# Pooling input of a hybrid decoder step: own and preceding tokens projected together, with the score maxima spread anew

## The chip, the cores and the metric

The kernel runs on the 8 cores of one Trainium2 chip. All cores run one program on different data: each has 256 of the 2048 prompt tokens as its own queries and one of 8 decoding samples. A core has TensorE (PE), VectorE (DVE), ScalarE (ACT), GpSimd (POOL) and SyncE (SP, which issues most DMAs); they run in order, each by itself, and meet at semaphores. The metric is the device time of the slowest core, in microseconds (us).

## The reference

One decoder layer. All in float32:

```python
h = rmsnorm(x, norm_w) * (1 + scale) + shift
z = h @ w_in                   # q latent | kv latent | rotary key | attention gate | pool input u | pool gate
...                            # multi-head latent attention, prompt (causal) and sample (paged cache)
u_ext = concatenate([prev, u], axis=1)
cs = cumsum(u_ext, axis=1)     # cs0: with a zero row in front
for g, w in enumerate((2, 4, 8, 16)):          # 128 channels each
    wsum = cs0[:, PREV + 1:PREV + 1 + t] - cs0[:, PREV + 1 - w:PREV + 1 - w + t]
    outs.append(wsum / minimum(pos + 1, w) - u)
y = (einsum(outs, w_pool) + b_pool) * pool_scale
mixed = concatenate([att * silu(g_att), y * silu(g_pool)])
x = x + gate * (mixed @ w_out); y = rmsnorm(x, final_norm_w)
```

Group g of the pool input so needs `u` of the token itself and of the 1, 3, 7 or 15 tokens ahead of it.

## The kernel before

A core owns 16 tokens out of each of the 16 blocks of 128: `OWN` = 256 columns, and with the sample (twice) `T` = 258. For the pooling it also has the 16 tokens in front of each of these stretches, the halo, another 256 columns. `x_own` holds both. Products of float32 numbers are made of a high and a low part: `mm3` (L168 to L172) issues three matmuls, high by high, high by low and low by high, so a projection of 128 output channels over 1024 inputs is 24 matmuls.

The program has hand-written lists of items, `QUERIES`, `MIDDLE` and `LAST`; every engine walks the same list and does its own share of each item. `QUERIES` projects the queries and splits the halo; in `MIDDLE` stand, in this order, `uo` and `uh` for each of four groups (pool input of own and of halo tokens, from `h_hi`/`h_lo` and `halo_hi`/`halo_lo`), `ga` (attention gate), `gp` (pool gate) and `y` (the pooling's linear map). Between them stand 40 items `max` (`maxima`, L1555: scores of a unit of 128 keys by up to 512 query columns into one of two banks; DVE folds them into `macc`, L1126 and L1130), four behind each `uo` and `uh` and two behind each `ga`, and one item at a time of the sample's attention (`s_new`, `s_piece`, `s_score`, `s_turn` and so on). `s_piece` (L1584) turns a piece of the cache into bank 5, and ACT copies it out (L768). Behind `gp` stands `mt` (L1660), which needs all maxima; behind `y` stands `mr`.

Projections use two banks in turn (`ring`). ACT copies `uo` and `uh` into `u_ext` (L779 to L783). POOL sums windows of `u_ext` (`windows`, L591) and DVE finishes them in `pooling` (L1099) at item `ga`; windows of a group wait for the pooling of the group before.

Weights come by SP (`load_w`, L507) into three raw slots. ACT makes `w_hi` (L731) once the projection two entries back is done (`SPLIT_AFTER`, `LAST_USE`), then DVE makes `w_lo` (L1049), or POOL for the four `u` entries (L599). DVE holds the split behind a `uh` back until the last maximum of its run.

Ahead of `MIDDLE`: ACT makes `h_hi` (`own_high`, L684) and DVE `h_lo` (`own_low`, L1030 and L1035), chunk by chunk, while the last key tiles run on PE (the last sum is L1410). In `QUERIES`, two chunks of the halo are split behind each `nope` item: `halo_high` (ACT, L690) and `halo_low` (DVE, L1040); `qn_lo` (L1075) of the same item frees the projection's bank. `halo_hi` and `halo_lo` lie where the key weights `wk_*` lay, so `halo_high` waits for all key tiles (`xs_used`).

Of the kernel before, what the change touches and what calls it, by code (L numbers as in the profile page):

```python
# [35 lines left out]
TH = 2 * OWN  # L36
H = 8
# [103 lines left out]
ON_RING = {"q", "q_sum", "nope", "rope", "abs", "vt", "uo", "uh", "ga", "gp", "y", "gate_turn", "mt", "mr", "fin", "uv", "out"}  # L141
# [3 lines left out]
LAST_USE.update({("uh", g): f"u{g}" for g in range(NG)})  # L145
# [29 lines left out]
def build(nc, t, o):  # L175
# [134 lines left out]
    k = Map(nc, halo_at, w_at)  # L310
# [171 lines left out]
    with block:  # L482
        @block.sync
        def _(sp):
# [60 lines left out]
            for e in range(5, len(ENTRIES)):  # L545
                if ENTRIES[e] == "out1":

                    for g in range(NG):
                        emptied(sp, ("uo", g))
# [16 lines left out]
        def _(pool):  # L566
# [9 lines left out]
            def windows(g, step):  # L576

                emptied(pool, ("uo", g))
                emptied(pool, ("uh", g))

                pool.wait_ge(tab2_in, 80)
                pool.tensor_tensor(u_ext[:, g, 0, 0:CH], u_ext[:, g, 0, 0:CH], halo_keep[:], ALU.mult).then_inc(u_masked, 1)
# [46 lines left out]
            for item in QUERIES + MIDDLE:  # L629
                if item in SPLIT_AFTER and SPLITS[SPLIT_AFTER[item]] in POOL_SPLITS:  # L630
                    split_low(SPLIT_AFTER[item])
                if item[0] == "uh":
# [15 lines left out]
        def _(act):  # L648
# [30 lines left out]
            def own_high():  # L679

                act.activation(h_hi[:, :, OWN:], bh[:, :, 1:2].broadcast_to([P, KC, 2]), ACT.Copy).then_inc(h_hi_ready, 1)
                for c in range(KC):
                    act.wait_ge(xo_scaled, c + 1)
                    act.activation(h_hi[:, c, 0:OWN], xo[:, c, 0:OWN], ACT.Identity, bias=coef_b[:, c, 0:1]).then_inc(h_hi_ready, 1)  # L684
# [85 lines left out]
            def middle_item(item):  # L770
# [155 lines left out]
        def _(dve):  # L926
# [101 lines left out]
            def own_low():  # L1028
                dve.wait_ge(h_hi_ready, 1)
                dve.tensor_tensor(h_lo[:, :, OWN:], bh[:, :, 1:2].broadcast_to([P, KC, 2]), h_hi[:, :, OWN:].bitcast(F32),  # L1030
                                  ALU.subtract).then_inc(h_ready, 1)
                for c in range(KC):
                    dve.wait_ge(h_hi_ready, c + 2)
                    dve.wait_ge(xo_scaled, c + 1)
                    dve.scalar_tensor_tensor(out=h_lo[:, c, 0:OWN], in0=xo[:, c, 0:OWN], scalar=coef_b[:, c, 0:1], in1=h_hi[:, c, 0:OWN].bitcast(F32),  # L1035
                                             op0=ALU.add, op1=ALU.subtract).then_inc(h_ready, 1)
# [303 lines left out]
            held = None  # L1340
# [28 lines left out]
        def _(pe):  # L1369
# [127 lines left out]
            def project(item, name, cols):  # L1497
# [3 lines left out]
                width = cols[0].shape[2]  # L1501

                order = [*range(NG, KC), *range(NG)] if item[0] == "out" else range(KC)
                for i, c in enumerate(order):
# [6 lines left out]
                    last = mm3(pe, bank[:, 0:width], parts(name, c), [x[:, c, :] for x in cols], i == 0, i == KC - 1)  # L1511
# [110 lines left out]
            def middle_item(item):  # L1622
# [7 lines left out]
                if kind in ("uo", "ga", "gp"):  # L1630
                    project(item, f"{kind[0] if kind == 'uo' else kind}{n}", [h_hi, h_lo])
                if kind == "uh":
# [37 lines left out]
            def last_item(item):  # L1670
# [35 lines left out]
                if kind == "out":  # L1706
                    project(item, f"out{n}", [m_hi, m_lo])
# [190 lines left out]
```

## Time and profile before

| | us |
|---|---|
| runs shown | 404.03, 400.23, 401.09 |
| median | 401.09 |
| profiled execution, span of the slowest core (2) | 398.6 |
| spans of the eight cores | 388.1 to 398.6 |
| PE busy in it | 316.0 (79%) |
| DVE busy | 230.8 (58%) |
| ACT busy | 174.7 (44%) |
| POOL busy | 102.5 (26%) |

The span runs from the first to the last instruction on the core; the device time of the profiled execution is not listed apart, and the median of the runs lies 2.5 us over its span. In the rows below, a time of an instruction is in us from the span's start; "x8" are eight instructions merged; what stands in brackets is how long the engine was idle before and which instruction ended that. A merged group's busy time starts with its first instruction and ends with its last. PEclk is the granted TensorE clock as a share of 2.4 GHz.

### The profile page before, as it was taken

Reading aid. Unit: us, or ns where it says so; the run is one execution under the profiler, and the core shown is the slowest. Engines: PE = TensorE matmul, PEld = TensorE weight load, DVE = VectorE, ACT = ScalarE, POOL = GpSimd, SP = SyncE. Lnnn points to the kernel's source line nnn. Section 1 sums busy time; section 2 is a strip of 40 time slices with the busy share of each in tenths; the row PEclk is TensorE's granted clock in tenths of the full one; section 3 lists DMA queues with packets and bytes.
Section 4 is the critical chain, followed back from the end, with each engine's and each line's share of the span. In section 5 each row is a group of like instructions: output and inputs, shape, how many; then the busy total and the mean of one; then the engine's idle time right before and its main releaser. Section 6 shows DMA issues by size and latency. Waiting matters only on the chain.

```text
span 398.6 us, 6336 instructions; the slowest of 8 cores (388.1 to 398.6 us)
## 1 busy us (share of the span) xinstructions
PE 316.0 (79%) x2415; PEld 235.3 (59%) x2415; DVE 230.8 (58%) x425; ACT 174.7 (44%) x364; POOL 102.5 (26%) x96
## 2 busy tenths in 40 slices
PE   2649976897797666489999999967988989769970
PEld 0125544565567453267678689854776867568960
DVE  2058427525898785743334577553678686855543
ACT  3056222555595584541122226264656565514420
POOL 2043304121400000220220026000868687600000
PEclk9999995676989898659999999996999999969995
DMA  7999999816584357621110134481000000004306
GB/s 174 300 258 233 258 221 301 295 54 178 174 92 79 106 185 271 163 71 26 54 53 4 50 103 110 115 209 55 0 2 0 0 2 0 0 2 105 107 1 106
DMA packets 41390, 45.04 MB, mean 113 GB/s; under 512 B 5200, under 2 KB 31952, under 8 KB 41104
## 3 DMA queue, kind: packets, MB, share of 16 engines
q1 hardware_dynamic: 40720, 40.71, 38.2%
q0 software_dynamic: 640, 3.93, 4.0%
q8 instruction: 19, 0.31, 0.4%
q14 instruction: 11, 0.09, 0.1%
HBM read 42.20 MB, written 2.43 MB: 112 GB/s over the span
## 4 chain that ended last, share of the span: by engine, by line
PE 53%; DVE 18%; DMA 10%; ACT 8%; issue 7%; POOL 1%; SPq 1%; DVEq 0%; ACTq 0%; POOLq 0%
PE bank L170 9%; PE bank L171 7%; PE bank L172 7%; DMA x_raw<-in_x_t 6%; PE bank L1691 5%; DVE rden L1204 3%; DMA ada<-in_ada_w 2%; DVE macc L1130 2%; PE bank L1402 2%; DMA w_raw<-in_ada_w 2%; PE bank L1561 2%; DVE x_lo L940 2%; PE bank L1417 2%; ACT k_stack L715 2%; PE bank L1684 2%
## 5 line engine op out<-in xcount | busy, mean ns | idle before, releaser
L645 POOL TENSOR_TENSOR dacc<-dacc,p_raw 128x512 f32<-128x512 f32 (+2 forms) x36 | 47.7, 1326 | 12.0 <-ACT p_hi L823 8.7
L1197 DVE TENSOR_TENSOR p_lo<-p_raw,p_hi 128x512 fp32r<-128x512 f32 (+2 forms) x40 | 34.5, 875 | 19.0 <-ACT p_hi L823 18.7
L574 POOL TENSOR_TENSOR x_sq<-x_raw 128x512 f32<-128x512 f32 x20 | 23.9, 1208 | 74.0 <-DMA x_raw<-in_x_t 44.8
L940 DVE TENSOR_TENSOR x_lo<-x_raw,x_hi 128x512 fp32r<-128x512 f32 x32 | 28.1, 887 | 24.4 <-ACT x_hi L654 24.2
L1049 DVE TENSOR_TENSOR w_lo<-w_raw,w_hi 128x1024 fp32r<-128x1024 f32 (+1 forms) x22 | 26.7, 1214 | 20.7 <-ACT w_hi L731 20.6
L170 PE MATMUL bank<-h_hi,w_hi 128*128 128x258 f32 x112 | 33.6, 300 | 1.5 <-DVE w_lo L1049 1.4
L822 ACT ACTIVATE p_raw<-bank 128x512 f32<-128x512 f32 (+2 forms) x40 | 21.8, 545 | 25.6 <-PE bank L1684 25.5
L171 PE MATMUL bank<-h_lo,w_hi 128*128 128x258 f32 x112 | 32.1, 287 | 0.0
L172 PE MATMUL bank<-h_hi,w_lo 128*128 128x258 f32 x112 | 32.1, 287 | 0.0
L1130 DVE TENSOR_TENSOR macc<-macc,bank 128x512 f32<-128x512 f32 (+2 forms) x36 | 22.1, 613 | 17.2 <-PE bank L1563 14.2
L654 ACT ACTIVATE x_hi<-x_raw 128x512 fp32r<-128x512 f32 x32 | 19.9, 623 | 26.6 <-DMA x_raw<-in_x_t 26.3
L731 ACT ACTIVATE w_hi<-w_raw 128x1024 fp32r<-128x1024 f32 (+1 forms) x26 | 26.8, 1031 | 0.0
L170 PE MATMUL bank<-x_hi,wk_hi 128*128 128x512 f32 x32 | 19.3, 603 | 8.4 <-DVE x_lo L940 8.4
L170 PEld LDWEIGHTS bank<-h_hi,w_hi 128*128 128x128 f32 x112 | 21.8, 194 | 4.4 <-issue 3.5
L171 PEld LDWEIGHTS bank<-h_lo,w_hi 128*128 128x128 f32 x112 | 21.9, 196 | 0.0
L172 PEld LDWEIGHTS bank<-h_hi,w_lo 128*128 128x128 f32 x112 | 21.7, 194 | 0.0
L823 ACT ACTIVATE p_hi<-bank 128x512 fp32r<-128x512 f32 (+2 forms) x40 | 21.6, 539 | 0.0
L599 POOL TENSOR_TENSOR w_lo<-w_raw,w_hi 128x1024 fp32r<-128x1024 f32 x4 | 9.4, 2362 | 45.3 <-ACT w_hi L731 45.3
L170 PE MATMUL bank<-m_hi,w_hi 128*128 128x258 f32 x64 | 19.4, 303 | 0.8 <-DVE w_lo L1049 0.8
L1691 PE MATMUL bank<-p_hi,v_hi 128*128 128x512 f32 (+2 forms) x40 | 15.5, 387 | 4.7 <-DVE p_lo L1197 4.6
L1561 PE MATMUL bank<-qa_hi,ck_hi 128*128 128x512 f32 (+2 forms) x40 | 16.5, 412 | 2.8 <-DVE macc L1126 1.2
L1375 PE MATMUL bank<-ada,c_act 128*32 128x256 f32 x128 | 13.6, 506 | 6.5 <-DMA ada<-in_ada_w 6.5
(295 smaller groups left out, 835.0 us busy)
## 6 DMA issues: line engine op xcount, KB each, us to landing
ada<-in_ada_w SPq DMA_DIRECT2D x16, 512.0 KB, 8.2
x_raw<-in_x_t SPq DMA_DIRECT2D x32, 256.0 KB, 8.5
w_raw<-in_w_own SPq DMA_DIRECT2D x14, 512.0 KB, 4.6
w_raw<-in_ada_w SPq DMA_DIRECT2D x8, 512.0 KB, 4.8
w_raw<-in_w_out SPq DMA_DIRECT2D x8, 512.0 KB, 4.5
x_own<-in_x_own SPq DMA_DIRECT2D x1, 2048.0 KB, 17.2
out_y<-y_out SPq DMA_DIRECT2D x4, 258.0 KB, 6.0
out_ckv<-ckv POOLq DMA_DIRECT2D x1, 1024.0 KB, 11.3
```

What stands on the lines that cost most here:

```text
L170: pe.matmul(out, lhs[0], rhs[0], start=first, stop=False)
L171: pe.matmul(out, lhs[0], rhs[1], start=False, stop=False)
L172: return pe.matmul(out, lhs[1], rhs[0], start=False, stop=last)
L574: pool.tensor_tensor(x_sq[e % SQ_SLOTS][:], raw[:], raw[:], ALU.mult).then_inc(x_sq_pool, 1)
L645: pool.tensor_tensor(dacc[:, j, :, c0:], dacc[:, j, :, c0:], unit_view(p_raw[u % 3], u), ALU.add).then_inc(den_added, 1)
L731: act.activation(w_hi[i % PART_SLOTS][:, 0:width], w_raw[e % RAW_SLOTS][:, 0:width], ACT.Copy).then_inc(w_hi_ready, 1)
L940: dve.tensor_tensor(x_lo[e % HL_SLOTS][:], x_raw[e % X_SLOTS][:], x_hi[e % HL_SLOTS][:].bitcast(F32), ALU.subtract).then_inc(x_lo_ready, 1)
L1049: dve.tensor_tensor(w_lo[i % PART_SLOTS][:, 0:width], w_raw[e % RAW_SLOTS][:, 0:width], w_hi[i % PART_SLOTS][:, 0:width].bitcast(F32), ALU ...
L1130: dve.tensor_tensor(macc[:, j, :, c0:], macc[:, j, :, c0:], view, ALU.max).then_inc(max_read, 1)
L1197: dve.tensor_tensor(p_lo[n % 3][:, 0:size], p_raw[n % 3][:, 0:size], p_hi[n % 3][:, 0:size].bitcast(F32), ALU.subtract).then_inc(p_lo_read ...
L1561: pe.matmul(out, ck_hi[:, keys_at], qa_hi[:, j, :, c0:], start=True, stop=False, skip_group_check=True)
L1691: last = pe.matmul(out, v[:, kb, :], unit_view(p[n % 3], n), start=(first and i == 0), stop=(end and i == 2), skip_group_check=True)
```

## The change

The pool input of a group is projected once, item `u`, for own tokens and just the preceding ones that its window needs: 16, 48, 112 or 240 halo columns (15 at most for each of 16 blocks) ahead of the 258, so 274, 306, 370 and 498 columns. For that the halo goes into the same tiles as the own tokens, in front of them and ordered by distance (`HALO` = 240 columns, all blocks at one distance together): `h_hi` takes the room of the old `h_hi` and `h_lo`, and `h_lo` that of the halo tiles. So `halo_high` and `halo_low` write with a step of 16 elements, and `own_low` waits for all key tiles instead of `halo_high`. ACT copies the bank in three instructions. In `MIDDLE`, six maxima stand behind each `u` and four behind each `ga`, two sample items behind each projection; DVE's held split stands behind the second maximum, after `u` and after `ga`. The sample's probabilities move to the place of `ckt`.

```diff
-    proj = ([x for g in range(NG) for x in (("uo", g), ("uh", g))] + [("ga", g) for g in range(NG)]
+    proj = ([("u", g) for g in range(NG)] + [("ga", g) for g in range(NG)]
...
-        for _ in range(4 if p[0] in ("uo", "uh") else 2):
+        for _ in range(6 if p[0] == "u" else 4):
             if maxima:
                 items.append(maxima.pop(0))
-        if early:
-            items.append(early.pop(0))
+        for _ in range(2):
+            if early:
+                items.append(early.pop(0))
...
-    h_hi, h_lo = m("h_hi", [P, KC, T], F32R), m("h_lo", [P, KC, T], F32R)
-    halo_at = m.at
-    halo_hi, halo_lo = m("halo_hi", [P, KC, OWN], F32R), m("halo_lo", [P, KC, OWN], F32R)
+    h_hi = m("h_hi", [P, KC, TW], F32R)
+    m.at = halo_at = h_at + 2 * KC * T * 4
+    h_lo = m("h_lo", [P, KC, TW], F32R)
...
-    k = Map(nc, halo_at, w_at)
+    k = Map(nc, ckt_at, crt_at)
     s_prob, s_probt = k("s_prob", [P, 2, 512]), k("s_probt", [P, 2, GRP, P])
...
+    def past(tile, c):
+        return tile[:, c, 0:HALO].rearrange("p (d b) -> p b d", b=NB)
+
+    def past_own(c):
+        return xo[:, c, OWN:].rearrange("p (b d) -> p b d", b=NB)[:, :, 1:]
...
             def halo_high(c):
-                act.wait_ge(xs_used, KC * XN)
                 act.wait_ge(bh_summed, 1)
-                act.activation(halo_hi[:, c, :], xo[:, c, OWN:], ACT.Identity, bias=coef_b[:, c, 0:1]).then_inc(halo_hi_ready, 1)
+                act.activation(past(h_hi, c), past_own(c), ACT.Identity, bias=coef_b[:, c, 0:1]).then_inc(halo_hi_ready, 1)
...
-                if kind == "uo":
-                    bank, free = ring_item(item)
-                    act.activation(state[:, n, PREV:], bank[:, OWN:OWN + 1], ACT.Copy)
-                    act.activation(u_ext[:, n, :, CH:], bank[:, 0:OWN].rearrange("p (b c) -> p b c", b=NB), ACT.Copy).then_inc(free, 1)
-                if kind == "uh":
-                    bank, free = ring_item(item)
-                    act.activation(u_ext[:, n, :, 0:CH], bank[:, 0:OWN].rearrange("p (b c) -> p b c", b=NB), ACT.Copy).then_inc(free, 1)
+                if kind == "u":
+                    bank, free = ring_item(item)
+                    reach = (2 << n) - 1
+                    own = reach * NB
+                    act.activation(state[:, n, PREV:], bank[:, own + OWN:own + OWN + 1], ACT.Copy)
+                    act.activation(u_ext[:, n, :, CH:], bank[:, own:own + OWN].rearrange("p (b c) -> p b c", b=NB), ACT.Copy)
+                    act.activation(u_ext[:, n, :, CH - reach:CH], bank[:, 0:own].rearrange("p (d b) -> p b d", b=NB), ACT.Copy).then_inc(free, 1)
...
             def own_low():
                 dve.wait_ge(h_hi_ready, 1)
+                dve.wait_ge(xs_used, KC * XN)
...
             def halo_low(c):
                 dve.wait_ge(halo_hi_ready, c + 1)
-                dve.scalar_tensor_tensor(out=halo_lo[:, c, :], in0=xo[:, c, OWN:], scalar=coef_b[:, c, 0:1], in1=halo_hi[:, c, :].bitcast(F32),
+                dve.scalar_tensor_tensor(out=past(h_lo, c), in0=past_own(c), scalar=coef_b[:, c, 0:1], in1=past(h_hi, c).bitcast(F32),
                                          op0=ALU.add, op1=ALU.subtract).then_inc(halo_ready, 1)
...
-                if item in SPLIT_AFTER and item[0] == "uh":
-                    held = SPLIT_AFTER[item]
+                if item in SPLIT_AFTER and item[0] in ("u", "ga"):
+                    held, passed = SPLIT_AFTER[item], 0
                 elif item in SPLIT_AFTER:
                     split_low(SPLIT_AFTER[item])
-                if held is not None and item[0] == "max" and MIDDLE[MIDDLE.index(item) + 1][0] != "max":
+                passed += item[0] == "max"
+                if held is not None and passed == 2:
                     split_low(held)
                     held = None
...
-                    project(item, f"u{n}", [halo_hi, halo_lo])
+                    project(item, f"u{n}", [h_hi, h_lo], slice(HALO - ((2 << n) - 1) * NB, TW))
```

## Rows read from the trace of the kernel before

**Rows 1.** The page, the chain that ended last, share of the span by engine.
```profile
PE 53%; DVE 18%; DMA 10%; ACT 8%; issue 7%; POOL 1%; SPq 1%; DVEq 0%; ACTq 0%; POOLq 0%
```

**Rows 2.** Table by stage: stretch, length, busy by engine, granted clock, DMA.
```profile
177.00:181.30 4.30, 4.30 (x26) 4.29 (x25) 0.69 (x1) 0.60 (x1) 0.08 (x1) 0.66 0.51 122
181.30:230.20 48.90, 46.05 (x292) 34.48 (x290) 22.61 (x37) 10.09 (x21) 5.73 (x5) 1.00 0.12 33
230.20:246.60 16.40, 16.40 (x126) 15.12 (x123) 12.01 (x29) 7.89 (x15) 8.06 (x10) 1.00 0.44 117
...
276.50:346.70 70.20, 65.13 (x304) 50.08 (x304) 49.57 (x51) 44.40 (x89) 52.28 (x40) 1.00 0.00 1
```

**Rows 3.** Timeline of PE: start, length, engine, line, operation, out<-in, idle before.
```profile
169.66 0.69 PE L1382 MATMUL bank<-ident,mod 128*128 128x128 f32 x2 [6.09 <-DVE qa_lo L1094]
...
177.04 0.55 PE L170 MATMUL bank<-h_hi,w_hi 128*128 128x258 f32 x1
...
181.27 0.40 PE L1561 MATMUL bank<-qa_hi,ck_hi 128*128 128x512 f32 x1
...
219.38 0.39 PE L1561 MATMUL bank<-qa_hi,ck_hi 128*128 128x512 f32 x1
...
220.78 0.50 PE L1561 MATMUL bank<-qa_hi,ck_hi 128*128 128x512 f32 x1 [0.31 <-DVE macc L1126]
...
222.14 0.60 PE L1584 MATMUL bank<-ident,cache_kr 128*128 128x128 f32 x4
222.49 0.36 PE L170 MATMUL bank<-halo_hi,w_hi 128*128 128x256 f32 x1
...
225.45 0.40 PE L1561 MATMUL bank<-qa_hi,ck_hi 128*128 128x512 f32 x1
...
250.57 0.66 PE L1660 MATMUL bank<-ident,macc 128*128 128x128 f32 x4 [0.83 <-DVE macc L1130]
...
276.78 0.40 PE L1681 MATMUL bank<-qa_lo,ck_hi 128*128 128x512 f32 x1
277.01 0.40 PE L1682 MATMUL bank<-qa_hi,ck_lo 128*128 128x512 f32 x1
```

**Rows 4.** Timeline of DVE.
```profile
117.27 0.18 DVE L1030 TENSOR_TENSOR h_lo<-shift_and_sample_h,h_hi 128x16 fp32r<-128x16 f32 x1
117.67 3.29 DVE L1035 SCALAR_TENSOR_TENSOR h_lo<-x_own,coef_b,h_hi 128x256 fp32r<-128x256 f32 x8 [0.22 <-ACT h_hi L684]
...
142.40 0.87 DVE L1040 SCALAR_TENSOR_TENSOR halo_lo<-x_own,coef_b,halo_hi 128x256 fp32r<-128x256 f32 x2
143.19 0.42 DVE L1075 TENSOR_TENSOR qn_lo<-bank,qn_hi 128x258 fp32r<-128x258 f32 x1
...
207.99 3.06 DVE L1130 TENSOR_TENSOR macc<-macc,bank 128x512 f32<-128x512 f32 x4 [2.65 <-PE bank L1563]
...
216.61 1.22 DVE L1049 TENSOR_TENSOR w_lo<-w_raw,w_hi 128x1024 fp32r<-128x1024 f32 x1
```

**Rows 5.** Timeline of PE, last key sum and first `rope` projection.
```profile
118.13 0.40 PE L1410 MATMUL bank<-x_sq,ones 128*32 128x128 f32 x8
...
144.88 0.36 PE L170 MATMUL bank<-ql_hi,w_hi 128*128 128x258 f32 x1 [0.17 <-DVE qn_lo L1075]
```

**Rows 6.** Timeline of ACT.
```profile
142.16 0.90 ACT L690 ACTIVATE halo_hi<-x_own,coef_b 128x256 fp32r<-128x256 f32 x2
...
222.78 0.60 ACT L768 ACTIVATE crt<-bank 128x512 f32<-128x512 f32 x1 [2.76 <-PE bank L1584]
...
225.93 1.05 ACT L731 ACTIVATE w_hi<-w_raw 128x1024 fp32r<-128x1024 f32 x1
```

**Rows 7.** DVE by line and shape, 176 to 251 us: busy us, mean ns.
```profile
L1158 DVE TENSOR_REDUCE pick<-ident 128x8 f32<-128x32 f32 x1 | 0.2, 187 | 0.0
L1105 DVE TENSOR_REDUCE wsum_s<-state 128x1 f32<-128x16 f32 x1 | 0.2, 164 | 0.0
...
L1105 DVE TENSOR_REDUCE wsum_s<-state 128x1 f32<-128x8 f32 x1 | 0.1, 141 | 0.0
```

More of the change, by code:

```diff
@@ L36 @@
 TH = 2 * OWN
+HALO = (CH - 1) * NB
+TW = HALO + T
 H = 8
@@ L140 @@
 LAST = last_schedule()
-ON_RING = {"q", "q_sum", "nope", "rope", "abs", "vt", "uo", "uh", "ga", "gp", "y", "gate_turn", "mt", "mr", "fin", "uv", "out"}
+ON_RING = {"q", "q_sum", "nope", "rope", "abs", "vt", "u", "ga", "gp", "y", "gate_turn", "mt", "mr", "fin", "uv", "out"}
 RING = {item: i for i, item in enumerate(x for x in QUERIES + MIDDLE + LAST if x[0] in ON_RING)}
 LAST_USE = {("q", 0): "q0", ("q", 1): "q1", ("nope", 3): "uq_nope", ("rope", 1): "uq_rope", ("abs", H - 1): "uk", ("uv", 3): "uv"}
-LAST_USE.update({("uh", g): f"u{g}" for g in range(NG)})
+LAST_USE.update({("u", g): f"u{g}" for g in range(NG)})
 LAST_USE.update({(k, g): f"{k}{g}" for k in ("ga", "gp") for g in range(NG)})
@@ L548, in _ @@
                     for g in range(NG):
-                        emptied(sp, ("uo", g))
+                        emptied(sp, ("u", g))
                     sp.dma_start(o["u_last"], u_ext[:, :, NB - 1, CH:]).then_inc(u_out, 16)
@@ L576, in windows @@
             def windows(g, step):
-                emptied(pool, ("uo", g))
-                emptied(pool, ("uh", g))
+                emptied(pool, ("u", g))
+                first = CH + 1 - (2 << g)
                 pool.wait_ge(tab2_in, 80)
-                pool.tensor_tensor(u_ext[:, g, 0, 0:CH], u_ext[:, g, 0, 0:CH], halo_keep[:], ALU.mult).then_inc(u_masked, 1)
+                pool.tensor_tensor(u_ext[:, g, 0, first:CH], u_ext[:, g, 0, first:CH], halo_keep[:, first:], ALU.mult).then_inc(u_masked, 1)
                 pool.wait_ge(u_masked, g + 1)
@@ L631, in _ @@
                     split_low(SPLIT_AFTER[item])
-                if item[0] == "uh":
+                if item[0] == "u":
                     windows(item[1], step)
@@ L679, in own_high @@
             def own_high():
-                act.activation(h_hi[:, :, OWN:], bh[:, :, 1:2].broadcast_to([P, KC, 2]), ACT.Copy).then_inc(h_hi_ready, 1)
+                act.activation(h_hi[:, :, HALO + OWN:], bh[:, :, 1:2].broadcast_to([P, KC, 2]), ACT.Copy).then_inc(h_hi_ready, 1)
                 for c in range(KC):
                     act.wait_ge(xo_scaled, c + 1)
-                    act.activation(h_hi[:, c, 0:OWN], xo[:, c, 0:OWN], ACT.Identity, bias=coef_b[:, c, 0:1]).then_inc(h_hi_ready, 1)
+                    act.activation(h_hi[:, c, HALO:HALO + OWN], xo[:, c, 0:OWN], ACT.Identity, bias=coef_b[:, c, 0:1]).then_inc(h_hi_ready, 1)
             def halo_high(c):
-                act.wait_ge(xs_used, KC * XN)
                 act.wait_ge(bh_summed, 1)
-                act.activation(halo_hi[:, c, :], xo[:, c, OWN:], ACT.Identity, bias=coef_b[:, c, 0:1]).then_inc(halo_hi_ready, 1)
+                act.activation(past(h_hi, c), past_own(c), ACT.Identity, bias=coef_b[:, c, 0:1]).then_inc(halo_hi_ready, 1)
             def square_keys(n):
@@ L1029, in own_low @@
                 dve.wait_ge(h_hi_ready, 1)
-                dve.tensor_tensor(h_lo[:, :, OWN:], bh[:, :, 1:2].broadcast_to([P, KC, 2]), h_hi[:, :, OWN:].bitcast(F32),
+                dve.wait_ge(xs_used, KC * XN)
+                dve.tensor_tensor(h_lo[:, :, HALO + OWN:], bh[:, :, 1:2].broadcast_to([P, KC, 2]), h_hi[:, :, HALO + OWN:].bitcast(F32),
                                   ALU.subtract).then_inc(h_ready, 1)
@@ L1034, in own_low @@
                     dve.wait_ge(xo_scaled, c + 1)
-                    dve.scalar_tensor_tensor(out=h_lo[:, c, 0:OWN], in0=xo[:, c, 0:OWN], scalar=coef_b[:, c, 0:1], in1=h_hi[:, c, 0:OWN].bitcast(F32),
+                    dve.scalar_tensor_tensor(out=h_lo[:, c, HALO:HALO + OWN], in0=xo[:, c, 0:OWN], scalar=coef_b[:, c, 0:1], in1=h_hi[:, c, HALO:HALO + OWN].bitcast(F32),
                                              op0=ALU.add, op1=ALU.subtract).then_inc(h_ready, 1)
@@ L1495, in ring_bank, with project @@
                 return ring[i % 2]
-            def project(item, name, cols):
+            def project(item, name, cols, at=slice(HALO, TW)):
                 split_wait(pe, name)
                 bank = ring_bank(item)
-                width = cols[0].shape[2]
+                width = at.stop - at.start
                 order = [*range(NG, KC), *range(NG)] if item[0] == "out" else range(KC)
@@ L1510, in project @@
                         pe.wait_ge(m_ready, c + 1 if c < NG else 1)
-                    last = mm3(pe, bank[:, 0:width], parts(name, c), [x[:, c, :] for x in cols], i == 0, i == KC - 1)
+                    last = mm3(pe, bank[:, 0:width], parts(name, c), [x[:, c, at] for x in cols], i == 0, i == KC - 1)
                 last.then_inc(ring_done, 1)
@@ L1629, in middle_item @@
                     last.then_inc(ring_done, 1)
-                if kind in ("uo", "ga", "gp"):
-                    project(item, f"{kind[0] if kind == 'uo' else kind}{n}", [h_hi, h_lo])
-                if kind == "uh":
+                if kind in ("ga", "gp"):
+                    project(item, f"{kind}{n}", [h_hi, h_lo])
+                if kind == "u":
                     if n == 0:
                         pe.wait_ge(halo_ready, KC)
-                    project(item, f"u{n}", [halo_hi, halo_lo])
+                    project(item, f"u{n}", [h_hi, h_lo], slice(HALO - ((2 << n) - 1) * NB, TW))
                 if kind == "max":
@@ L1706, in last_item @@
                 if kind == "out":
-                    project(item, f"out{n}", [m_hi, m_lo])
+                    project(item, f"out{n}", [m_hi, m_lo], slice(0, T))
                     if n:
```

3 lines of the change are left out of this document (2 added, 1 removed).

## The prediction

> **What bounds the kernel now.** I read the chain of waits first: work on TensorE (PE) makes up 53% of it and VectorE (DVE) 18% [rows 1]. So I went to the stages that the change touches. In the table by stage, from the first pooling projection at 177.0 us to the end of the maxima, PE is busy 46.05 of 48.90 us and then 16.40 of 16.40, at full granted clock, while DVE is busy less than half and then three quarters of it [rows 2]. PE's own order of work therefore sets this stage's end: each microsecond taken from PE is gained, unless a wait takes its place. PE's timeline shows which wait can. A run of four maxima lasts from 219.38 to 222.14, 2.76 us, and inside it PE waits for a DVE `macc` (0.31 us shown at 220.78), because only two banks hold scores [rows 3]. PE runs two maxima ahead, and from the third it goes at DVE's pace. In the query stage ahead of it DVE and ScalarE (ACT) set the pace, which matters for two smaller edits.
>
> **The change part by part.**
>
> *Projections.* Today there are eight of 24 matmuls. The first takes 4.23 us (177.04 to 181.27); it starts at the lower clock, 0.66 on average in that stretch [rows 2, 3]. Each later one takes 2.96 (222.49 to 225.45), 0.123 a matmul of 256 or 258 columns [rows 3]. Together: 4.23 + 7 x 2.96 = 24.95. Four remain, of 274, 306, 370 and 498 columns. A 512-column matmul starts 0.23 after the one ahead of it (276.78, 277.01) [rows 3], so a column more costs (0.23 - 0.123)/256 = 0.42 ns. That gives 0.144, 0.171 and 0.224 a matmul for the last three, or 3.45, 4.10 and 5.38 us, and 4.5 for the first with its slow start: 17.4. **Gain 7.5 us.**
>
> *Maxima.* Before: eight runs of four, 22.1, and four runs of two at four matmuls of 0.23, 3.7; 25.8 in all. After: four runs of six behind `u`, four runs of four behind `ga`. Four `macc` in a row take 3.06 us on DVE with the last one 0.69 long, so one every 0.79 [rows 4]; a full-width run of six is 2.76 + 2 x 0.79 = 4.34, and I take 4.1, because three of the four runs hold narrower units of the diagonal. 4 x 4.1 + 4 x 2.76 = 27.4. **Loss 1.6 us.** Less work is hidden under projections, since there are four fewer of these to hide it.
>
> *The held weight split.* DVE's `w_lo` for `ga0` and `ga1` stood behind the last maximum of a run, where PE had gone on to a projection. It now stands behind the second. It lasts 1.22 us [rows 4]; queued behind it are four `macc`, and PE waits for the first of these before the fifth maximum. ACT's `w_hi` (1.05, behind the copies of `u`) ends about when the second `macc` does [rows 6], so no wait comes ahead of it. **Loss 1.1 us each in the runs behind u2 and u3, 2.2.** Behind u0 and u1 the split is GpSimd's. Behind `ga` the runs have four maxima, and the last two need only the first two `macc`: nothing, covered by the 3 us projection that follows; without that cover it would be 1.2 each.
>
> *Cache pieces.* Two items of the sample's attention now stand behind each `u` instead of one. Pieces 5 and 6, 7 and 8, and piece 9 with `s_score` 1 follow each other directly, and the second waits until ACT has emptied bank 5. Today the projection behind piece 9 starts at 222.49, while ACT's copy of it runs from 222.78 to 223.38 [rows 3, 6]: so 0.9 of waiting, three times. **Loss 2.7 us.**
>
> *After the maxima.* The last `macc` no longer ends behind GpSimd's windows of the fourth group: four maxima and a split, 4 x 0.79 + 1.22 = 4.4 us of DVE, now stand between the last two poolings. The 0.83 us that `mt` waits at 250.57 go [rows 3]. **Gain 0.8 us.**
>
> The middle stage: -7.5 + 1.6 + 2.2 + 2.7 - 0.8 = **-1.8 us**. Weights are split earlier behind u0, so SP's loads are issued earlier; no load stands on the chain here.
>
> *The wait in `own_low`.* `h_lo` now lies over the key weights and DVE waits for the last key tile's sums. These end on PE at 118.13 + 0.40 = 118.53; today DVE starts its first `h_lo` at 117.27 [rows 4, 5]. Behind it in DVE's queue are the eight `h_lo`, which the first query projection takes in turn, then the reciprocal for the third key block, its stacking and the next weight split; all of them are on the chain. Of the 1.26 us, a little comes back since the eight need not follow ACT any more (3.29 us today, one each 0.41, against 0.395 for two `halo_lo`). **Loss 1.1 us.**
>
> *Halo splits.* Eight ACT and eight DVE instructions shrink from 256 to 240 elements, but now write with a step of 16 words, and DVE reads `h_hi` with that step too. No row shows a stepped write. Below: nothing. Above: the one stepped SBUF read, 32 elements, takes 0.187 against 0.164 for 16 in a row and 0.141 for 8: at most 1.4 or 1.9 ns an element, where DVE's pace is 1.0 ((1.22 - 0.69)/512) [rows 4, 7]. Read and write together would then cost 0.8 or 1.8 ns more on each of 240 elements, 0.2 or 0.43 us an instruction. I take 0.2, from the nearer row, and 0.43 as the upper end. ACT's 0.45 an instruction has room beside it [rows 6]. Four of DVE's stand between the first `qn_lo` and the first `rope` projection, which waits for the third `qn_lo` at 144.88 [rows 4, 5]; the gate's weight loads follow from there. **Loss 0.8 us, 0 to 1.7.**
>
> Here the Trainium skill speaks against the change: Vector Engine (DVE) Microarchitecture Reference, section "Measured stream behaviour on trn2", says that a DVE port keeps full rate only for runs of at least two adjacent words, and gives 2.50 ns a column for a destination that steps 24 words, against 1.054. By that figure a halo split would cost an estimated 240 x 1.45 ns = 0.35 us more and the four on the path 1.4 instead of 0.8, which would put the time at 401.8. The short row above points the same way with less, and no run here shows such a write yet.
>
> ACT's three copies of a `u` bank, one of them stepped, lie beside the run of maxima, 4 us long; the other bank is free meanwhile. GpSimd's mask is shorter and off the path. The sample's probabilities only move to other memory.
>
> **Sum.** -1.8 + 1.1 + 0.8 = +0.1 us on the profiled span of 398.6, so 398.7; that span is 2.5 under the median of the runs, 401.09, and what lies around it is untouched. Predicted: **401.2 us**, the likeliest outcome being that the columns saved on PE are handed back as waits.
>
> **Rivals.**
> (1) *The gain survives.* The two splits and the pieces fall into time in which PE would wait for DVE anyway, and the stepped writes are free: -7.5 + 1.6 - 0.8 + 1.1 = -5.6, so 395.5. For it: DVE and ACT have idle time all through the stage [rows 2]. Against it: PE waits for particular instructions, not for an engine's share, and each of these has a known place in its queue. Half of it would give 398.3.
> (2) *The stepped halo is dear,* on ACT as well. At the upper 0.43 on DVE the sum is +1.0, 402.1; if ACT's stepped writes took three times as long as today (0.9 more each), DVE would wait for them and the path grow by 3.6 instead of 0.8: 404.0. It makes the change slower than before from 0.2 an instruction on, and by over 1% from 1.2. For it: nothing hides DVE there. Against it: the 0.2 of the nearer row.
> (3) *PE's clock falls,* which is the case that is clearly slower. The wider projections are parted by longer runs at DVE's pace. If the granted clock fell to its lower level (1.2 of 2.4 GHz) behind each run, the 72 matmuls of u1 to u3, 12.9 us, would take up to twice as long: 414. It decides from a third of that on. Against it: the clock was low at 177 after an idle time of 6.09 us, and the longest wait that I add is 0.9; in the attention stage, with waits of a few tenths throughout, it stayed at 1.00 [rows 2, 3].
> (4) *The change doesn't do what it says* would mean that PE's matmul time didn't follow columns; the 0.123 and 0.23 speak against that.
>
> **How the numbers follow.** A measurement of this kernel can tell about 1%, 4.0 us, from no change. Forecast, 400 to 403: 0.55. Gain kept in part, 397.1 to 400: 0.12; kept nearly whole, under 397.1: 0.10. Halo dear, 403 to 405.1: 0.13. Clock or a dearer stall, over 405.1: 0.10. So faster 0.10, same 0.80, slower 0.10, and a range from 397.2 to 404.9, which leaves out the two outer cases; the forecast's own range is 400 to 403.
>
> **What would show it.** In the changed kernel's profile: the four projections taking about 4.5, 3.45, 4.1 and 5.4 us on PE; runs of six of about 4.1, and a microsecond more behind u2 and u3 with `w_lo` between the second and third `macc`; PE waiting 0.9 for ACT's copy in front of pieces 6 and 8 and of `s_score` 1; DVE's first `h_lo` starting behind the last key sum; `halo_lo` longer than 0.44; `mt` not waiting. I am wrong if PE's stage gets shorter by over 5 us, if `halo_lo` takes 1.5 us or more, or if the granted clock between 181 and 230 falls below 1.00.

## The result, and the profile after

| | before | after |
|---|---|---|
| median of 20 runs each, us | 401.73 | 403.55 |
| ratio of after to before, with its 95% interval | | 1.0051 [1.0026, 1.0076] |
| span of the slowest core in the profiled execution, us | 398.6 (core 2) | 402.0 (core 5) |
| PE busy in it, us, instructions | 316.0, 2415 | 309.4, 2319 |

The change costs 2.0 us (1.0 to 3.1). Some executions of either kernel run with a lower clock on half of the chip and take some per cent longer; the ratio leaves these out. PE is busy 6.6 us less and the kernel is slower. Rows below are of core 2, as before, where nothing else is said.

The page of the kernel after, busy time and the chain that ended last:

```profile
PE 309.4 (77%) x2319; PEld 226.0 (56%) x2319; DVE 230.8 (57%) x425; ACT 175.0 (44%) x364; POOL 102.7 (26%) x96
...
PE 55%; DVE 17%; DMA 11%; issue 7%; ACT 7%; SPq 1%; DVEq 0%; ACTq 0%
```

Still a chain of PE's own work [rows 1]. The table by stage, same columns as [rows 2], the third number from the right being the granted clock, for cores 2 and 5 of the kernel after:

```profile
core 2: us, PE busy (x) PEld busy (x) DVE busy (x) ACT busy (x) POOL busy (x), PEclk, DMA share, GB/s
...
205.00:210.00 5.00, 3.57 (x12) 1.71 (x11) 4.26 (x6) 0.32 (x2) 0.00 (x0) 0.86 0.34 92
210.00:216.00 6.00, 5.61 (x17) 4.72 (x18) 0.00 (x0) 0.93 (x2) 0.00 (x0) 0.55 0.06 12
216.00:222.00 6.00, 5.25 (x23) 3.50 (x21) 2.61 (x4) 1.65 (x4) 0.00 (x0) 1.00 0.00 0
...
core 5: us, PE busy (x) PEld busy (x) DVE busy (x) ACT busy (x) POOL busy (x), PEclk, DMA share, GB/s
205.00:210.00 5.00, 4.46 (x21) 3.06 (x19) 2.33 (x3) 1.54 (x4) 0.00 (x0) 1.00 0.01 2
210.00:216.00 6.00, 4.42 (x21) 3.29 (x22) 2.84 (x5) 1.20 (x2) 0.00 (x0) 1.00 0.30 87
```

The clock stood at 1.00 through this stage before [rows 2]. Now core 2 is granted 0.55 from 210 to 216, close to the lower level of 1.2 GHz. All other cores but core 5 fall as well between 200 and 234 (0.54 to 0.72 in the lowest stretch of each), and cores 0, 1, 4 and 7 fall twice, with 1.00 between. PE's timeline shows where it begins on core 2:

```profile
119.15 0.40 PE L1423 MATMUL bank<-x_sq,ones 128*32 128x128 f32 x8
...
145.71 0.36 PE L173 MATMUL bank<-ql_hi,w_hi 128*128 128x258 f32 x1 [0.49 <-DVE qn_lo L1087]
...
197.47 0.60 PE L1597 MATMUL bank<-ident,cache_ck 128*128 128x128 f32 x4
198.75 0.66 PE L1597 MATMUL bank<-ident,cache_ck 128*128 128x128 f32 x4 [0.69 <-ACT ckt L779]
...
203.31 0.40 PE L1574 MATMUL bank<-qa_hi,ck_hi 128*128 128x512 f32 x1
...
204.73 0.49 PE L1574 MATMUL bank<-qa_hi,ck_hi 128*128 128x512 f32 x1 [0.32 <-DVE macc L1138]
...
207.25 0.50 PE L1574 MATMUL bank<-qa_hi,ck_hi 128*128 128x512 f32 x1 [1.00 <-DVE macc L1142]
...
208.65 1.05 PE L1597 MATMUL bank<-ident,cache_ck 128*128 128x128 f32 x4
210.39 1.11 PE L1597 MATMUL bank<-ident,cache_ck 128*128 128x128 f32 x4 [0.69 <-ACT ckt L779]
...
211.71 0.62 PE L174 MATMUL bank<-h_lo,w_hi 128*128 128x498 f32 x1
212.13 0.62 PE L175 MATMUL bank<-h_hi,w_lo 128*128 128x498 f32 x1
...
222.55 0.39 PE L1574 MATMUL bank<-qa_hi,ck_hi 128*128 128x256 f32 x1 [0.99 <-DVE macc L1142]
...
224.97 1.12 PE L1601 MATMUL bank<-crt,qr_s 128*128 128x512 f32 x2 [0.69 <-ACT crt L779]
...
253.53 0.60 PE L1673 MATMUL bank<-ident,macc 128*128 128x128 f32 x4
```

The waits are those of the prediction: 1.0 behind the held split (207.25, 222.55), three for ACT's copy of a piece (198.75, 210.39, 224.97), none ahead of `mt` (253.53). A wait in brackets counts from the recorded end of the work ahead, and work overlaps: from the start of the first piece to the second it is 1.28 (197.47 to 198.75), where 0.35 was enough before (222.14 to 222.49 in [rows 3]), so 0.93 are lost. But a piece takes 0.60 at 197.47 and 1.05 at 208.65, and matmuls of `u3` start 0.42 apart (211.71, 212.13), where 512 columns took 0.23 [rows 3]. DVE and then ACT:

```profile
119.69 0.18 DVE L1042 TENSOR_TENSOR h_lo<-shift_and_sample_h,h_hi 128x16 fp32r<-128x16 f32 x1 [1.79 <-PE bank L1423]
119.80 3.26 DVE L1047 SCALAR_TENSOR_TENSOR h_lo<-x_own,coef_b,h_hi 128x256 fp32r<-128x256 f32 x8
122.97 0.95 DVE L983 RECIPROCAL mod<-mod 128x128 f32<-128x128 f32 x1
...
144.02 1.22 DVE L1052 SCALAR_TENSOR_TENSOR h_lo<-x_own,coef_b,h_hi 128x240 fp32r<-128x240 f32 x2
145.13 0.43 DVE L1087 TENSOR_TENSOR qn_lo<-bank,qn_hi 128x258 fp32r<-128x258 f32 x1
...
205.38 1.22 DVE L1061 TENSOR_TENSOR w_lo<-w_raw,w_hi 128x1024 fp32r<-128x1024 f32 x1
206.52 3.06 DVE L1142 TENSOR_TENSOR macc<-macc,bank 128x512 f32<-128x512 f32 x4
```

```profile
144.00 1.19 ACT L701 ACTIVATE h_hi<-x_own,coef_b 128x240 fp32r<-128x240 f32 x2
...
209.74 0.60 ACT L779 ACTIVATE ckt<-bank 128x512 f32<-128x512 f32 x1 [4.68 <-PE bank L1597]
```

DVE now waits for the last key sum (119.69); two stepped halo splits take 1.11 (144.02 to 145.13), 0.79 before [rows 4]; ACT's pair takes 1.19 against 0.90 [rows 6].

The time can be followed in three stretches, as a mean over the eight cores of one profile: from the last key sum to the reciprocal behind `own_low`, 2.57 before and 3.42 after; from there to `u0`, 56.5 and 57.4; and the **middle stage**, from the first matmul of `u0` to the first transposition of `mt`, 73.8 and 75.0. From there to the first score it is 25.9 in both.

### The profile page after: what moved, and what is told of

The parts are those of the page before. It is cut to its first block, busy times and chain, and to the rows that moved or that the text cites. A ratio compares the mean times of both kernels' runs of the same rounds, so it can differ in the third digit from the quotient of the medians.

```text
span 402.0 us, 6133 instructions; the slowest of 8 cores (392.2 to 402.0 us)
## 1 busy us (share of the span) xinstructions
PE 309.4 (77%) x2319; PEld 226.0 (56%) x2319; DVE 230.8 (57%) x425; ACT 175.0 (44%) x364; POOL 102.7 (26%) x96
## 4 chain that ended last, share of the span: by engine, by line
PE 55%; DVE 17%; DMA 11%; issue 7%; ACT 7%; SPq 1%; DVEq 0%; ACTq 0%
PE bank L173 9%; PE bank L175 7%; PE bank L174 7%; DMA x_raw<-in_x_t 6%; PE bank L1704 5%; DMA w_raw<-in_ada_w 3%; DVE rden L1216 3%; DVE macc L1142 2%; PE bank L1415 2%; DMA ada<-in_ada_w 2%; PE bank L1574 2%; PE bank L1697 2%; DVE x_lo L951 2%; PE bank L1693 2%; PE bank L1695 2%
## 5 line engine op out<-in xcount | busy, mean ns | idle before, releaser
L173 PE MATMUL bank<-h_hi,w_hi 128*128 128x258 f32 (+4 forms) x112 | 35.2, 314 | 2.4 <-DVE w_lo L1061 1.4
L174 PE MATMUL bank<-h_lo,w_hi 128*128 128x258 f32 (+4 forms) x112 | 33.8, 302 | 0.0
L175 PE MATMUL bank<-h_hi,w_lo 128*128 128x258 f32 (+4 forms) x112 | 33.7, 301 | 0.0
L173 PE MATMUL bank<-x_hi,wk_hi 128*128 128x512 f32 x32 | 17.9, 560 | 9.3 <-DVE x_lo L951 9.3
```

Source lines behind the costliest of these rows:

```text
L173: pe.matmul(out, lhs[0], rhs[0], start=first, stop=False)
L174: pe.matmul(out, lhs[0], rhs[1], start=False, stop=False)
L175: return pe.matmul(out, lhs[1], rhs[0], start=False, stop=last)
```

## The experiments

Theory A: the fall of PE's clock, a consequence of the new waits, turned a gain of the middle stage into a loss. Theory B: the waits and the query stage's edits are the loss, and the clock only falls where PE would wait anyway. All ratios are to the kernel before, run on the same chip. The last column is the lowest granted clock that any core shows in a stretch of 5 or 6 us between 200 and 240.

| run | ratio, 95% interval | middle stage, us | clock |
|---|---|---|---|
| before | 1 | 73.8 | 1.00 |
| after | 1.0051 [1.0026, 1.0076] | 75.0 | 0.54 |
| after, waits filled | 1.0014 [0.9970, 1.0057] | 72.2 | 1.00 |
| after, split late | 0.9947 [0.9913, 0.9981] | 70.3 | 1.00 |
| after, pieces apart | 0.9911 [0.9875, 0.9948] | 68.3 | 1.00 |
| after, both of these | 0.9921 [0.9892, 0.9950] | 66.6 | 1.00 |
| both, all columns | 1.0032 [1.0000, 1.0063] | 72.6 | 1.00 |
| before, query edits | 1.0035 [0.9997, 1.0074] | 73.9 | 1.00 |
| after, maxima inside | 0.9845 [0.9803, 0.9887] | 64.8 | 0.74 |
| the same, `own_low` later | 0.9816 [0.9776, 0.9857] | 64.6 | 0.70 |
| the same, fewer maxima in `ga` | 0.9700 [0.9661, 0.9739] | 61.0 | 1.00 |
| before, maxima inside | 1.0058 [1.0029, 1.0087] | 76.3 | 0.72 |
| the same, pooling last | 1.0073 [1.0038, 1.0107] | 75.9 | 0.72 |
| the same, splits held | 0.9817 [0.9771, 0.9864] | 66.0 | 1.00 |

**The waits filled.**

```diff
+            def fill(times):
+                for _ in range(times):
+                    pe.matmul(B[7][:], ck_hi[:, 0:P], qa_hi[:, 0], start=True, stop=True, skip_group_check=True)
...
+                if u in (16, 22):
+                    fill(4)
...
+                if item in (("s_piece", 6), ("s_piece", 8), ("s_score", 1)):
+                    fill(3)
```

> The changed kernel, with TensorE kept busy inside the waits that the change added: four matmuls of 512 columns into an unused bank ahead of the fifth maximum behind u2 and behind u3 (4 x 0.23 = 0.92 us in a wait of 1.0), and three (0.69 us) ahead of the second piece of each pair and of the second sample score (wait 0.69). Nothing is taken away; the results of these matmuls are not used. Theory A (the granted clock): in the changed kernel's trace it fell below 1.00 between 200 and 234 us on seven of eight cores; the middle stage (u0 to mt) is 72.1 us on the one core where it stayed at 1.00 and 75.0 as a mean. With the waits filled the clock stays at 1.00 on all cores, the stage is about 72 us on each, and the time falls by 2 to 3 us, to 400.5 to 401.5. Theory B (the waits themselves and the query stage are the loss, the clock fell where TensorE would have waited anyway): the time stays within 0.7 us of the changed kernel's 403.5, whatever the clock does.

PE's timeline of this kernel, behind `u2` and at the start of `u3` (L1569 is the filler):

```profile
197.53 1.10 PE L1569 MATMUL bank<-qa_hi,ck_hi 128*128 128x512 f32 x4
198.69 0.50 PE L1580 MATMUL bank<-qa_hi,ck_hi 128*128 128x512 f32 x1
...
200.41 0.95 PE L1569 MATMUL bank<-qa_hi,ck_hi 128*128 128x512 f32 x3
201.35 0.66 PE L1603 MATMUL bank<-ident,cache_ck 128*128 128x128 f32 x4
...
202.07 0.39 PE L174 MATMUL bank<-h_lo,w_hi 128*128 128x498 f32 x1
202.30 0.39 PE L175 MATMUL bank<-h_hi,w_lo 128*128 128x498 f32 x1
```

PE has 17 matmuls more and nothing less to do. The clock stays at 1.00 on all cores between 200 and 240, matmuls of `u3` start 0.23 apart again, and the middle stage is 70.6 to 73.0 on the eight cores, where seven of after's lie from 74.3 to 76.8 and the eighth, core 5, at 72.1. So 2.8 us of the stage were the clock: theory A, by the stage. The fall isn't peculiar to the one profiled execution: as a mean of cores and runs, the granted clock of a whole run is 0.900 in the kernel after (17 runs), 0.907 with the waits filled (9) and 0.909 in the kernel before (29). The time itself came down by 0.4 points, with an interval that holds both theories; what the clock costs is shown for the stage, not for the time.

**The split late.** One edit undone: the held split behind `u2` and `u3` stands after the sixth maximum.

```diff
-                if held is not None and passed == 2:
+                if held is not None and passed == (6 if item[1] < 24 else 2):
```

> The changed kernel with one edit undone: behind u2 and u3 DVE makes the held weight split after the last (sixth) maximum of the run, as the kernel before did, and not after the second. My step priced the split at 1.1 us behind u2 and u3 each, and the trace shows waits of 1.00 and 0.99 there. If these are lost time and nothing else: 2.0 us less, 401.5, with the clock falling as before. Theory A (the clock falls because of these waits): the clock stays nearer 1.00 as well and up to 3 us more come back, 398.5 to 400.5. Rival: the waits only move, because ga0 then waits for its split or DVE is late with the next maxima: 403 to 404, with a PE wait ahead of ga0 or ga1.

The waits of 1.0 are gone and none comes in their place. The stage loses 4.7: the 2.8 of the clock and 1.96 for the two waits, my 1.1 each. The waits of 0.69 stay and don't bring the clock down alone.

**The pieces apart.** Behind `u1` to `u3`, the first item of a pair moves behind the third maximum.

```diff
+            if p[0] == "u" and i and k == 2:
+                items.append(early.pop(0))
-        for _ in range(2):
+        for _ in range(1 if p[0] == "u" and i else 2):
```

> The changed kernel with the second sample item of a pair kept behind the run and the first moved into it, behind its third maximum (pieces 5, 7 and 9 so stand between maxima, pieces 6 and 8 and the second sample score at the end). The trace shows 0.69 us of waiting for ScalarE's copy ahead of each second item, three times. If that is lost time: 2.1 us less, 401.5; and since a piece (four transposes, 0.6 us) then lies in a run at DVE's pace where TensorE waits 0.3 for each maximum, up to 1.5 us more, 400.0. Theory A (clock): these waits are part of what lets the clock fall, and it stays nearer to 1.00: down to 399. Rival: ScalarE's copy of the first piece comes late behind its copies of u and its weight split, the wait is only moved: 403 to 404.

PE's timeline behind `u2`, a piece now inside the run, and the second piece at its end:

```profile
200.63 0.60 PE L1599 MATMUL bank<-ident,cache_ck 128*128 128x128 f32 x4
...
202.59 0.50 PE L1576 MATMUL bank<-qa_hi,ck_hi 128*128 128x512 f32 x1 [0.90 <-DVE macc L1144]
...
203.95 0.60 PE L1599 MATMUL bank<-ident,cache_ck 128*128 128x128 f32 x4
```

The waits for ACT are gone. The stage loses 6.7: 2.8 for the clock, 2.8 for three times 0.93, and 1.1 more. Of this 0.3 are the split's waits, 0.90 and 0.75 where they were 1.00 and 0.99; the rest I put down, without a run for it, to transpositions running where PE had waited. The split's waits stay otherwise, again without the clock falling. In these profiles either kind of wait alone leaves it up; in the kernel after both stand close together.

**Both.**

> The changed kernel with both earlier edits together: the held split behind u2 and u3 after the sixth maximum, and the first sample item of each pair behind the third maximum. The middle stage (u0 to mt, mean of the cores) was 75.0 us in the changed kernel, 72.2 with the waits filled, 70.3 with the split late alone and 68.4 with the pieces apart alone. If the clock is one term (2.8, given back by either edit, and only once) and the waits are others that add (2.0 for the two splits, 3.8 for the pieces), it comes to 75.0 - 2.8 - 2.0 - 3.8 = 66.4, and the ratio to the kernel before to about 0.986. Rival: split and pieces compete for the same DVE time (the later split delays the first maxima of the next run), then no more than the better of the two alone, 68.4 and 0.991.

The stage came out as worked out (66.6 against 66.4), so clock, split and pieces are three terms, and the clock's counts once. The time did not follow: its ratio is that of the pieces alone within the intervals. What held it back isn't shown.

**All columns.** The same kernel with every `u` at 498 columns, `slice(0, TW)`.

> The changed kernel with the split late and the pieces apart (the pair of edits run together before), and the narrowing undone: each of the four pool projections takes all 498 columns, and ScalarE copies the same part of the bank as before. It asks whether columns taken from TensorE are gained when its clock stays up. By 0.42 ns a column and 24 matmuls: u0 +2.3, u1 +1.9, u2 +1.3, each then about 5.5 us long where u1 and u2 were 3.49 and 4.15; together 5.5. If TensorE sets the stage's end, the middle stage goes from 66.6 to 72.1 us and the ratio from 0.992 to 1.005. Rival: longer projections only fill time in which TensorE would wait for DVE's maxima in the next run, less than 2 us more, ratio under 0.997.

The stage is 6.0 longer, 5.5 expected: with the clock up, PE sets its end and columns count in full.

**The query edits alone, in the kernel before.**

```diff
                 dve.wait_ge(h_hi_ready, 1)
+                dve.wait_ge(xs_used, KC * XN)
...
-                act.activation(halo_hi[:, c, :], xo[:, c, OWN:], ...
+                act.activation(past(halo_hi, c), past_own(c), ...
```

(and `halo_low` alike, with the copy of `uh` reading the new order.)

> The kernel before with only the change's two edits in the query stage: own_low waits for all key tiles, and the halo splits on ScalarE and DVE write with a step of 16 words (256 elements each, in the old halo tiles, ordered by distance); projections, maxima and sample items are those of before. By my steps: 1.1 for the wait (the changed kernel's trace shows 1.07) and 0.17 to 0.2 for each of four halo splits on the path, 0.7 to 0.8: 1.8 us more than the kernel before, 403.5, with the middle stage as before (73.8 us from u0 to mt). That would put nearly the whole loss of the change (2.0 us) into the query stage and leave the middle stage at about nothing. Rival: the query stage has slack (the first pooling projection starts when a weight load or a gate's load lands): within 0.5 us of the kernel before, and the whole loss lies in the middle stage.

The interval reaches from nothing to 3.0 us; 1.4 is its middle. The stretches are sharper. To the reciprocal it is 3.42 on each core, as after. From there to `u0` a profile's mean varies, 55.9 to 56.6 in the four kernels without these edits (56.3 as their mean) and 56.2 to 57.9 in the eight with both (57.3). So 0.85 and 1.0, 1.85 in all.

**Maxima inside the projections** (TensorE issues them between a projection's chunks).

```diff
                     last = mm3(pe, bank[:, 0:width], parts(name, c), [x[:, c, at] for x in cols], i == 0, i == KC - 1)
+                    for extra in inside.get((item, i), ()):
+                        middle_item(extra)
```

> The changed kernel with its maxima issued inside the projections: TensorE puts five maxima between the eight chunks of each of u0 to ga3 (behind chunks 1, 2, 4, 5, 6), pieces 5 to 9 of the cache stand ahead of or inside u1 to u3, and the held split stands behind a run's last maximum. The other engines' work is the same. If DVE's pace inside the runs is what remains in the middle stage (TensorE waits about 0.3 us for each maximum from the third on, less where a narrower unit comes), these waits go: projections 17.9 + 11.9, 40 maxima at about 0.43 = 17.5, sample items 6, gp0 3.0, in all 56 us; with some waits of DVE behind its splits 57 to 61, and a ratio to the kernel before of 0.955 to 0.97. Rival: DVE becomes the bound (its 40 maxima 28 us, six splits 7.3 and four poolings), and TensorE waits for maxima in the middle of projections: 62 to 66 us, 0.975 to 0.985.

No wait is left in `u0` to `u3`, but in `ga` there is. DVE's timeline on core 0, then PE's:

```profile
220.80 1.23 DVE L1080 TENSOR_TENSOR w_lo<-w_raw,w_hi 128x1024 fp32r<-128x1024 f32 x1 [1.03 <-ACT w_hi L761]
221.95 0.40 DVE L1134 SCALAR_TENSOR_TENSOR pooled<-win,u_ext 128x240 f32<-128x240 f32 x1
...
222.70 3.85 DVE L1161 TENSOR_TENSOR macc<-macc,bank 128x512 f32<-128x512 f32 x5
```

```profile
223.43 0.50 PE L1598 MATMUL bank<-qa_hi,ck_hi 128*128 128x512 f32 x1 [1.31 <-DVE macc L1161]
```

The rival held: 64.8. DVE waits for ACT's `w_hi`, splits and pools before it takes up the maxima again.

**`own_low` later in it.** Chunks 0 and 1 ahead of the wait, the sample's columns of `h_lo` behind it.

> The changed kernel with maxima inside the projections, as in the run before the last, and own_low's wait put two chunks later: h_lo of chunks 0 and 1 lies over the raw key weights, whose last use is long past, so DVE makes these two first and waits for the last key tile only then. My step put 1.1 us on this wait, and the trace shows 1.07 from the last key sum to the reciprocal behind own_low. Two of eight splits at 0.41 then lie ahead of the wait: 0.8 less in that stretch (3.42 to about 2.6), and 0.8 less in the time, ratio about 0.2 points under the run with maxima inside alone. Rival: TensorE's q0 then waits for chunk 1 where it waited for chunk 0, or the first pooling projection is set by something later, and the time stays.

DVE's timeline on core 0, where the last key sum ended at 119.90:

```profile
119.10 0.88 DVE L1067 SCALAR_TENSOR_TENSOR h_lo<-x_own,coef_b,h_hi 128x256 fp32r<-128x256 f32 x2 [0.60 <-ACT h_hi L715]
119.97 0.18 DVE L1063 TENSOR_TENSOR h_lo<-shift_and_sample_h,h_hi 128x16 fp32r<-128x16 f32 x1
120.06 2.46 DVE L1067 SCALAR_TENSOR_TENSOR h_lo<-x_own,coef_b,h_hi 128x256 fp32r<-128x256 f32 x6
122.44 0.94 DVE L1002 RECIPROCAL mod<-mod 128x128 f32<-128x128 f32 x1
```

The stretch falls from 3.42 to 2.54 (2.65 as a mean), as expected; 0.3 points in the ratio lie within the intervals.

**Fewer maxima in `ga`, pooling last.**

> The run with maxima inside and own_low's later wait, with the waits that its trace shows removed. TensorE waits there for maxima inside ga0 to ga3 (0.89, 1.29, 1.75 and 0.66 us on core 0), as DVE does the pooling and a weight split before it takes up the maxima of a run. Here the pooling of a group stands behind the last maximum of its ga run, and the runs are 6, 7, 7, 7 maxima in u0 to u3 and 4, 3, 3, 3 in ga0 to ga3. If these waits are the loss: 4.6 us less, middle stage 64.6 to 60.0, ratio from 0.982 to 0.970. Rival: the poolings, now later, delay the pool's linear map: the stretch from mt to the first score, 25.8 us in every run so far, grows by what the middle stage loses.

0.970, as the first theory had it, and the stretch behind `mt` didn't grow. It is the fastest kernel of the study, 390.68 us. The waits inside `ga` fall from four to two (0.59, 1.07 on core 0). DVE's timeline there:

```profile
220.04 1.23 DVE L1085 TENSOR_TENSOR w_lo<-w_raw,w_hi 128x1024 fp32r<-128x1024 f32 x1 [1.04 <-ACT w_hi L765]
221.18 0.40 DVE L1139 SCALAR_TENSOR_TENSOR pooled<-win,u_ext 128x240 f32<-128x240 f32 x1
...
221.93 2.26 DVE L1166 TENSOR_TENSOR macc<-macc,bank 128x512 f32<-128x512 f32 x3
```

Between two runs DVE still splits and pools before it takes up maxima: behind the end of one run is ahead of the next. What differs from the run before is that three maxima follow there and not five, so I put the gain down to the fewer maxima in `ga`; no run has that edit alone.

**The kernel before with maxima inside, in three steps.**

> The kernel before, its list of items unchanged, with TensorE issuing each run of maxima inside the projection ahead of it (four behind chunks 1, 3, 4, 6 of each uo and uh, two behind chunks 2 and 5 of each ga). It tells what one projection instead of two is worth when no wait for DVE lies beside it. Middle stage before 73.8 us; its runs of maxima cost 25.8 and would cost about 17.5: 65.5. If the 7.5 us of fewer matmul columns count in full then, the changed kernel with maxima inside is 7 to 8 us shorter in this stage than this one and, with the dearer query stage, 5 to 6 us in all. Rival: with either list DVE sets the pace, both stages come out within 2 us of each other, and the joint projection is worth nothing, however the maxima stand.

> The kernel before with maxima inside its projections and its poolings behind the last maximum of each ga run: the waits of 2.20, 2.09 and 1.69 us that TensorE shows in front of maxima inside ga in the run without this edit should go, and its clock, which fell to 0.72 to 0.93 between 222 and 240 in that run, should stay at 1.00. The middle stage goes from 76.3 to about 66 (projections 25 + 12, maxima 17.5, sample items 6, gp0 3, some waits), the ratio to about 0.981. Beside the run with the joint projection in the same order this gives the worth of the joint projection when no DVE wait lies beside it: by my price 7.5 less the slower start of u0, about 6 to 7 us in the middle stage. Rival: the two come out within 2 us, and the joint projection's columns were covered by DVE.

> The kernel before with maxima inside, poolings behind the run, and now also DVE's weight splits behind ga held until the run's last maximum, as the changed kernel holds them. In the run without this edit the waits of 1.7 to 2.2 us inside ga1 to ga3 stayed where they were: there DVE makes the split ahead of the run's maxima, and the split needs the end of the very projection in which TensorE waits for a maximum. If that order was the cause, these waits go, the clock stays at 1.00 between 222 and 240, and the middle stage goes from 75.9 us to 65 to 67; the ratio to about 0.98. The joint projection, with 61.0 us in the same order, would then be worth 4 to 6 us in this stage and about 0.01 in the ratio, the query stage's edits taken off. Rival: DVE sets the pace, and the stage comes out at 61 to 63, the joint projection being worth less than 2 us there.

The first was slower than the kernel before. On core 0, DVE and PE:

```profile
238.19 1.23 DVE L1063 TENSOR_TENSOR w_lo<-w_raw,w_hi 128x1024 fp32r<-128x1024 f32 x1 [4.43 <-ACT w_hi L745]
239.33 1.47 DVE L1144 TENSOR_TENSOR macc<-macc,bank 128x512 f32<-128x512 f32 x2
```

```profile
240.07 0.79 PE L1580 MATMUL bank<-qa_hi,ck_hi 128*128 128x512 f32 x1 [2.09 <-DVE macc L1144]
```

Behind `ga`, DVE's split of that list stands ahead of the maxima and needs the end of the projection ahead; PE, inside the next, waits for the maxima behind it, and its clock falls to 0.72. I took the pooling for the cause, and the second run shows that it wasn't: waits of 2.20, 1.77 and 1.70 stayed. With the splits held until the run's end, one changed line (`item[0] in ("uh", "ga")`), the waits go, the stage falls from 75.9 to 66.0 and the ratio to 0.982. Beside it, the joint projection with fewer maxima in `ga` takes 61.0 and 0.970: 5.0 us of the stage and 1.2 points (0.6 to 1.8, the half widths of 0.0039 and 0.0047 added in squares), with `own_low`'s cheaper wait in it. That is what the change is worth in these two lists, though PE still waits 1.7 us there on core 0 and 0.3 in the list of before. It depends on the spread: with five maxima in every projection the joint one takes 64.6 and 0.982, no better a ratio than this kernel with its projections apart.

## Why the prediction was right and where it was wrong

The forecast of 401.2, nothing gained or lost, stands against 2.0 us lost: inside the range, just above the forecast's own upper end if the ratio is put on 401.09 (403.1), and within 1% of before as the likeliest class. It is not right by its steps: one that I had argued away was worth 2.8 us of the middle stage, more than the whole result. That the time stayed in the range all the same is luck: the step priced only a fall through all of `u1` to `u3`, and a shorter one happened to fit.

- **The step that failed is rival (3), "PE's clock falls".** Its "against it" read the longest new wait, 0.9 (though my own step for the split had 1.1), and the attention stage's clock of 1.00 with waits of a few tenths, as reasons that the clock would stay. It fell on seven of eight cores, which I had named as a sign of being wrong. The price was mis-sized as well: 13 us for all matmuls of `u1` to `u3`, where the clock was low for a part of them; 2.8 as measured by filling the waits.
- **Projections, 7.5 gained.** At full clock 3.49, 4.15 and 5.52 against 3.45, 4.10 and 5.38. `u0`, which starts at the lower clock, takes 4.9 as a mean of the cores (4.5 forecast from core 2's 4.23; the mean of the first was 4.5 before). Before: 4.5 + 7 x 2.96 = 25.2; after, at full clock: 18.1. That is 7.1, and the run with all columns shows that it counts.
- **The split, 1.1 each.** 1.00 and 0.99, and undoing it gave that back.
- **The pieces, 0.9 each.** 0.93, from start to start.
- **Maxima and `mt`.** Runs of six without DVE's split take 4.0 and 4.2 (4.1 forecast); `mt` no longer waits.
- **The middle stage, -1.8.** With the clock held, -1.5; with it, +1.2.
- **`own_low`, 1.1.** 0.97 to 1.07 on six cores; on the other two DVE had come later before, so 0.85 as a mean.
- **Halo, 0.2 an instruction, 0.8 on the path.** 0.16 an instruction by the start of the next (1.11 - 0.79 for two), and about 1.0 in the stretch to `u0`. The trace has 0.555 for 240 stepped columns where 256 in a row took 0.395; at 1.04 ns a column in a row, (1.22 - 0.69)/512 from [rows 4], that is an estimate of 1.8 ns a column for a step of 16 words. The figure that I had set beside my sum, 2.50 ns for a step of 24 words, from the Trainium skill, Vector Engine (DVE) Microarchitecture Reference, "Measured stream behaviour on trn2", is too high for it, and the measurement decides. The same table has 1.71 for a destination that hops by 4 KiB and 1.98 for all three operands hopping at every element, and the estimate lies between those.

So the query stage cost 1.85 (1.9 forecast), the middle stage 1.2 instead of giving 1.8. Together 3.1 as a mean over cores, at the upper end of what the runs say. The time is that of the slowest core, and in the profiled execution this was core 5, on which the clock hadn't fallen: a loss in the stage doesn't reach the time one for one.

## What to carry to other kernels

Price a new wait twice: for itself, and for the clock of what PE does behind it. Filling the waits with matmuls nobody reads is a cheap way to tell the two apart. Here the maxima, which DVE paces, did better inside PE's long projections than behind them, but only once nothing that needs a projection's end stood ahead of them in DVE's queue (75.9 us of the stage against 66.0).

## What was not expected of the hardware

The granted clock fell in a stage where PE never waited longer than 1.0 us. On core 2 it fell behind waits of 0.69, 0.32 and 1.00 (198.75, 204.73 and 207.25), before the next one of 0.69, since the piece ahead of that (208.65) is slow already, and it came back within `u3`; with either kind taken away it stayed at 1.00 from 200 to 240. The Trainium skill, TensorE: Matmul & The Clock Gate, section "A second HAM failure mode: psum-queue depth-cycling", tells of a kernel that cycles through PSUM banks and whose short idle times between groups of matmuls make the clock go back and forth; this trace agrees with that, with maxima in two banks in turn and a clock that goes from 1.00 to 0.54, back to 1.00 and to 0.81 on core 0 between 200 and 228. Such waits alone don't decide it, though. Core 5 had the same waits, 0.69, 0.32, 0.99 and 0.69, and kept 1.00; and in the run with maxima inside, core 0 waited 0.89, 1.31, 1.78 and 0.68 in `ga` and kept it too, where cores 3, 4 and 6 fell to 0.74 to 0.83. Why the one falls and the other doesn't is open.
